# Beginning the output projection of a token mixer inside the last cell of its recurrence

## The edit

The recurrence's stage now also makes parts for the projection. In the last cell (5, v), after a unit's own work, ScalarE makes the high parts of tiles 0, 1, 2, 6, 7 and 3 and of two weight tiles, VectorE the low parts of tiles 0, 1, 2, 6, 7 and 3 and of the first weight tile; tile 4 follows behind the last unit, and tile 5 when the last pair is scaled. The projection's stage has no wait for the stage before it on all engines. It takes the token tiles in the order 0, 1, 2, 6, 7, 3, 4, 5, and the block sums of pair 2 stand in `first_pair` behind the products of the second tile (latent tokens) and of the third (context tokens, layer 0). The high parts of the weights and the squares move to other columns of the buffer `PB`, and pairs 0 and 1 use tiles 15 and 16 of it for their roots.

```diff
--- before.py
+++ after.py
@@ -747,22 +747,24 @@
...
-        def first_pair(eng, weights, out, src, parts, normed):
+        def first_pair(eng, weights, out, src, parts, normed, order=range(KT), after=None):
...
             halves = [weights[3](eng, j) for j in range(2)]
-            for k in range(KT):
-                eng.wait_ge(tile_high.sem, normed[0] + k + 1)
+            for x, k in enumerate(order):
+                eng.wait_ge(tile_high.sem, normed[0] + x + 1)
                 for j in range(2):
...
                         for a, e, w in parts(j):
-                            nc.tensor.matmul(out(j, w)[:, 0:e - a], halves[j][z][:, k * P:(k + 1) * P], src[1][0](k, a, e), start=(k == 0 and z == 0), stop=False)
+                            nc.tensor.matmul(out(j, w)[:, 0:e - a], halves[j][z][:, k * P:(k + 1) * P], src[1][0](k, a, e), start=(x == 0 and z == 0), stop=False)
+                if after is not None:
+                    after(eng, x)
             for j in range(2):
-                for k in range(KT):
+                for x, k in enumerate(order):
                     if j == 0:
-                        eng.wait_ge(tile_normed.sem, normed[1] + k + 1)
+                        eng.wait_ge(tile_normed.sem, normed[1] + x + 1)
                     for a, e, w in parts(j):
-                        mm = nc.tensor.matmul(out(j, w)[:, 0:e - a], halves[j][0][:, k * P:(k + 1) * P], src[1][1](k, a, e), start=False, stop=(k == KT - 1))
+                        mm = nc.tensor.matmul(out(j, w)[:, 0:e - a], halves[j][0][:, k * P:(k + 1) * P], src[1][1](k, a, e), start=False, stop=(x == KT - 1))
                 mm.then_inc(tile_used, 1)
@@ -949,7 +951,7 @@
...
-        def residual(name, src, gate, with_ctx, parts_at, squares, loaded_x=None, rows=None):
+        def residual(name, src, gate, with_ctx, parts_at, squares, loaded_x=None, rows=None, begun=None):
@@ -958,8 +960,7 @@
...
             parts = token_parts(with_ctx)
-            normed = tile_high.reserve(KT), tile_normed.reserve(KT)
-            weights = weight_parts(g0, KT)
+            normed, weights, order, after = begun or ((tile_high.reserve(KT), tile_normed.reserve(KT)), weight_parts(g0, KT), range(KT), None)
             split_high, split_low, passes, _ = weights
@@ -972,7 +973,7 @@
...
                     mm.then_inc(out_turned.sem, 1)
-                first_pair(eng, weights, lambda j, w: bank[2 * j + w], parts_at, lambda j: parts, normed)
+                first_pair(eng, weights, lambda j, w: bank[2 * j + w], parts_at, lambda j: parts, normed, order, after)
                 for j in range(2, KT):
@@ -985,9 +986,9 @@
...
             def sca(eng):
-                split_high(eng, 0)
-                split_high(eng, 1)
-                for k in range(KT):
+                for j in range(0 if begun else 2):
+                    split_high(eng, j)
+                for k in range(0 if begun else KT):
                     if rows:
@@ -999,9 +1000,9 @@
...
             def vec(eng):
-                split_low(eng, 0)
-                split_low(eng, 1)
-                for k in range(KT):
+                for j in range(0 if begun else 2):
+                    split_low(eng, j)
+                for k in range(0 if begun else KT):
                     eng.wait_ge(tile_high.sem, normed[0] + k + 1)
@@ -1019,7 +1020,7 @@
...
                     ins.then_inc(dve_freed.sem, 1)
-            stage(tensor=ten, scalar=sca, vector=vec)
+            stage(flowing=begun is not None, tensor=ten, scalar=sca, vector=vec)
@@ -1381,7 +1382,7 @@
...
-        def recurrence(l, need_ctx, moved, reload):
+        def recurrence(l, need_ctx, moved, reload, weights):
@@ -1443,6 +1444,12 @@
...
             last_tok = heads[-1][1]
+            b_hd = head_scaled.reserve(3)
+            normed = tile_high.reserve(KT), tile_normed.reserve(KT)
+            order_k = [0, 1, 2, 6, 7, 3, 4, 5]
+            head_work = lambda i, a, b: pt((15, 16, N_PT)[i], a, b)
+            TILE_HIGH = {(5, 0): (0,), (5, 1): (1,), (5, 2): (2, 6), (5, 3): (7, 3)}
+            TILE_LOW = {(5, 1): (0,), (5, 2): (1, 2), (5, 3): (6, 7), (5, 4): (3,)}
             HEAD_SQUARE = {(4, 2): 0, (5, 1): 1}
@@ -1520,27 +1527,30 @@
...
-                def head_sum(i, w):
-                    x = len(heads) * i + w
-                    a, b, _ = heads[w]
-                    if w == 0:
-                        eng.wait_ge(head_squared.sem, b_hs + i + 1)
-                    if x:
-                        eng.wait_ge(head_read.sem, b_hr + x)
-                    nc.tensor.matmul(bank[7][:, 0:b - a], blk, pt(i, a, b), start=True, stop=True).then_inc(head_summed.sem, 1)
                 scores(0)
...
                     if (c, v) in HEAD_SUM and HEAD_SUM[c, v][1] < len(heads):
-                        head_sum(*HEAD_SUM[c, v])
+                        head_sum_in(eng, *HEAD_SUM[c, v])
                     if u + 1 < n:
...
                         contribution(u + 1)
-                for w in range(len(heads)):
-                    head_sum(2, w)
+
+            def close(eng, x):
+                if 1 <= x < 1 + len(heads):
+                    head_sum_in(eng, 2, x - 1)
+
+            def head_sum_in(eng, i, w):
+                x = len(heads) * i + w
+                a, b, _ = heads[w]
+                if w == 0:
+                    eng.wait_ge(head_squared.sem, b_hs + i + 1)
+                if x:
+                    eng.wait_ge(head_read.sem, b_hr + x)
+                nc.tensor.matmul(bank[7][:, 0:b - a], blk, head_work(i, a, b), start=True, stop=True).then_inc(head_summed.sem, 1)
@@ -1618,16 +1628,20 @@
...
                     eng.wait_ge(out_copied.sem, b_oc + upto_w[(4 + i) * NC])
-                    nc.scalar.activation(pt(i, 0, last_tok), Hv[:, 3 + i, 0:last_tok], ACT.Square).then_inc(head_squared.sem, 1)
+                    nc.scalar.activation(head_work(i, 0, last_tok), Hv[:, 3 + i, 0:last_tok], ACT.Square).then_inc(head_squared.sem, 1)
...
                     eng.wait_ge(head_summed.sem, b_hm + x + 1)
-                    nc.scalar.activation(pt(i, a, b), bank[7][:, 0:b - a], ACT.Ln, bias=cn("eps", 0, 1), scale=1.0 / DH).then_inc(head_read.sem, 1)
+                    nc.scalar.activation(head_work(i, a, b), bank[7][:, 0:b - a], ACT.Ln, bias=cn("eps", 0, 1), scale=1.0 / DH).then_inc(head_read.sem, 1)
                     if w == len(heads) - 1:
                         eng.wait_ge(head_read.sem, b_hr + x + 1)
-                        nc.scalar.activation(pt(i, 0, last_tok), pt(i, 0, last_tok), ACT.Exp, scale=-0.5).then_inc(head_root.sem, 1)
+                        nc.scalar.activation(head_work(i, 0, last_tok), head_work(i, 0, last_tok), ACT.Exp, scale=-0.5).then_inc(head_root.sem, 1)
+                def make_high(k):
+                    if 3 <= k < 6:
+                        eng.wait_ge(head_scaled.sem, b_hd + k - 2)
+                    nc.scalar.copy(MIXED[1][0](k, 0, last_tok), Hv[:, k, 0:last_tok]).then_inc(tile_high.sem, 1)
                 nc.scalar.preload_act_table_set(LOG_EXP)
@@ -1687,9 +1701,15 @@
...
                         head_log(*HEAD_SUM[c, v])
+                    for k in TILE_HIGH.get((c, v), ()):
+                        make_high(k)
+                    if (c, v) in ((5, 4), (5, 5)):
+                        weights[0](eng, v - 4)
+                make_high(4)
                 head_square(2)
...
                     head_log(2, w)
+                make_high(5)
@@ -1792,8 +1812,14 @@
...
                     tile = Hv[:, 3 + i, 0:last_tok]
-                    V(eng, nc.vector.scalar_tensor_tensor(tile, tile, pr("hgn", l), pt(i, 0, last_tok), ALU.mult, ALU.mult))
-                    nc.vector.tensor_tensor(tile, tile, pt(T_G + i, 0, last_tok), ALU.mult)
+                    V(eng, nc.vector.scalar_tensor_tensor(tile, tile, pr("hgn", l), head_work(i, 0, last_tok), ALU.mult, ALU.mult))
+                    nc.vector.tensor_tensor(tile, tile, pt(T_G + i, 0, last_tok), ALU.mult).then_inc(head_scaled.sem, 1)
+
+                def tile_low(k):
+                    eng.wait_ge(tile_high.sem, normed[0] + order_k.index(k) + 1)
+                    if 3 <= k < 6:
+                        eng.wait_ge(head_scaled.sem, b_hd + k - 2)
+                    nc.vector.tensor_tensor(MIXED[1][1](k, 0, last_tok), Hv[:, k, 0:last_tok], MIXED[1][0](k, 0, last_tok).bitcast(F32), ALU.subtract).then_inc(tile_normed.sem, 1)
                 for x in range(2):
@@ -1860,9 +1886,17 @@
...
                         head_apply(HEAD_APPLY[c, v])
+                    for k in TILE_LOW.get((c, v), ()):
+                        tile_low(k)
+                    if (c, v) == (5, 5):
+                        weights[1](eng, 0)
                 take(n - 1)
+                weights[1](eng, 1)
+                tile_low(4)
                 head_apply(2)
+                tile_low(5)
             stage(tensor=ten, scalar=sca, vector=vec)
+            return normed, weights, order_k, close
@@ -2547,10 +2581,11 @@
...
```

(7 more changed lines are left out.)

## The computation

```python
def step(s, xs):                               # one chunk of the gated recurrence
    ...
    o = jnp.einsum('bhts,bhsv->bhtv', scores, vc) + jnp.einsum('bhtk,bhkv->bhtv', qc * jnp.exp(a), s)
    ...
# both directions are added, then
y_l = (_rmsnorm(o_l, norm_w) * jax.nn.silu(_heads(g_l, HG_DV))).reshape(g_l.shape).astype(dtype)
...
mix = jnp.concatenate([na, hg, cv], axis=-1)
...
x = x + m_lat[2] * jnp.einsum('btm,md->btd', mix, w_out[l])
if need_ctx:                                   # layer 0 only
    cx = cx + m_ctx[2] * jnp.einsum('btm,md->btd', mix_c, w_out[l])
```

## The kernel as it stood

| | before |
|---|---|
| median of 3 runs | 4107.25 us |
| profiled execution, its own time | 4097.74 us |
| profiled execution, span | 4095.9 us |
| TensorE busy | 3755.3 us (92%) |
| VectorE busy | 2400.5 us (59%) |
| ScalarE busy | 1796.5 us (44%) |
| layer 0, stretch 520 to 540 us (last cell): TensorE, VectorE, ScalarE busy | 20.00, 12.93, 11.30 us |
| layer 0, last pair from its square to its gate, starts of first and last instruction | 558.32, 564.85 us |
| layer 1, the same | 1516.23, 1521.19 us |

### Its profile

The page is one execution under the profiler, slowest core; times in us unless marked ns, Lnnn a source line. Parts: engine busy times, 40 slices in busy tenths (PEclk is TensorE's granted clock), DMA queues, the critical chain, the costliest instruction groups (busy, mean ns, idle before and its releaser), DMA issues.

```text
span 4095.9 us, 52824 instructions
## 1 busy us (share of the span) xinstructions
PE 3755.3 (92%) x19920; PEld 2895.2 (71%) x19920; DVE 2400.5 (59%) x3434; ACT 1796.5 (44%) x2906; POOL 294.5 (7%) x378
## 2 busy tenths in 40 slices
PE   8998787998999677999999998899999999889998
PEld 7885466666787445555787776688777878657877
DVE  7865845886875775887775326566333332464332
ACT  3335733887423753786322326522233222463222
POOL 0110001100210001000221000011000000000001
PEclk9999577999999758999999999999999999999999
DMA  7551013997554003997685320177323222302222
GB/s 271 181 159 52 2 52 105 350 369 274 191 189 130 1 32 109 348 362 271 220 270 188 108 93 21 58 249 235 120 94 123 93 98 98 149 17 90 95 93 77
DMA packets 165546, 618.37 MB, mean 151 GB/s; under 512 B 18316, under 2 KB 20917, under 8 KB 164165
## 3 DMA queue, kind: packets, MB, share of 16 engines
q1 hardware_dynamic: 118384, 433.15, 30.2%
q0 software_dynamic: 40672, 147.61, 11.5%
q10 hardware_dynamic: 6262, 34.45, 2.2%
HBM read 595.94 MB, written 16.31 MB: 149 GB/s over the span
## 4 chain that ended last, share of the span: by engine, by line
PE 84%; DVE 8%; ACT 5%; issue 2%; DMA 1%; ACTq 0%; SPq 0%; DVEq 0%; POOL 0%; POOLq 0%
PE psum L2212 23%; PE psum L2225 12%; PE psum L828 12%; PE psum L1980 8%; PE psum L913 5%; PE psum L1999 4%; PE psum L983 4%; PE psum L759 3%; PE psum L1201 1%; PE psum L1211 1%; PE psum L765 1%; DVE spare L1307 1%; PE psum L1479 1%; ACT PB L1263 1%; PE psum L1936 1%
## 5 line engine op out<-in xcount | busy, mean ns | idle before, releaser
L781 ACT CAST small_r<-ring 128x1024 fp32r<-128x1024 f32 x280 | 292.6, 1048 | 1127.2 <-PE psum L828 336.1
L785 DVE TENSOR_TENSOR ring_r<-ring,small_r 128x1024 fp32r<-128x1024 f32 x280 | 342.2, 1225 | 749.8 <-ACT small_r L781 749.5
L781 ACT CAST PB_r<-ring 128x1024 fp32r<-128x1024 f32 x328 | 340.8, 1051 | 537.3 <-PE psum L2212 327.9
L785 DVE TENSOR_TENSOR ring_r<-ring,PB_r 128x1024 fp32r<-128x1024 f32 x328 | 395.1, 1222 | 217.9 <-ACT PB_r L781 216.5
L2212 PE MATMUL psum<-H_r,ring_r 128*128 128x512 f32 x1344 | 335.2, 391 | 0.0
L2212 PE MATMUL psum<-H_r,small_r 128*128 128x512 f32 x1344 | 327.7, 396 | 0.0
L2212 PE MATMUL psum<-H_r,PB_r 128*128 128x512 f32 x1344 | 318.3, 389 | 0.0
L2212 PEld LDWEIGHTS psum<-H_r,small_r 128*128 128x128 f32 x1344 | 253.0, 188 | 60.8
L2212 PEld LDWEIGHTS psum<-H_r,ring_r 128*128 128x128 f32 x1344 | 252.2, 188 | 55.2
L2212 PEld LDWEIGHTS psum<-H_r,PB_r 128*128 128x128 f32 x1344 | 252.3, 188 | 53.2
L828 PE MATMUL psum<-H_r,small_r 128*128 128x512 f32 (+1 forms) x1040 | 275.3, 368 | 0.1
(11 more groups left out here) (397 smaller groups left out, 6971.5 us busy)
## 6 DMA issues: line engine op xcount, KB each, us to landing
ring<-wtile SPq DMA_DIRECT2D x800, 512.0 KB, 5.0
spare<-wmod POOLq DMA_DIRECT2D x97, 512.0 KB, 4.9
H<-wmod POOLq DMA_DIRECT2D x48, 512.0 KB, 4.6
PB<-wmod POOLq DMA_DIRECT2D x48, 512.0 KB, 4.5
X<-wmod POOLq DMA_DIRECT2D x47, 512.0 KB, 5.0
h_rows<-PB POOLq DMA_DIRECT2D x10, 512.0 KB, 3.6
PB<-wmod SPq DMA_DIRECT2D x4, 1024.0 KB, 15.4
PB<-wshift SPq DMA_DIRECT2D x4, 1024.0 KB, 17.5
```

What stands on the lines that cost most here:

```text
L781: nc.scalar.copy(high(j), slot(g0 + j)).then_inc(high_ready.sem, 1)
L785: nc.vector.tensor_tensor(low(g0 + j), slot(g0 + j), high(j).bitcast(F32), ALU.subtract).then_inc(low_ready.sem, 1)
```

## A guess before measuring

TensorE was taken to set the time at the handover to the projection, where it stood nearly idle. About 6 us saved in each layer, 12 together of 4107.25, gave 4095 us, between 4085 and 4104.

## On the chip

The kernel needs nearly the same time, 0.42% less.

The changed kernel took 4084.64 us, the median of 10 executions (4078.08 to 4099.37); the kernel before took 4101.6 us in the executions beside them (10, 4088.23 to 4112.65). The ratio is 0.9958, with a 95% interval of 0.9944 to 0.9972: 17 us less, with 11 to 23 us inside the interval.

The account below looks back on a forecast made before the run.

Parts of the forecast that it names:

- The holes: TensorE's gaps between last output and first projection product, 12.7 us (layer 0) and 9.9 (layer 1), shrink to 2.5 to 4.
- The last pair's chain: Last head pair's squares, sums, root and gates, some 8 us, run under seven tiles of projection products in both layers.
- The sums between the products: Last pair's sums, placed between projection products of other tiles, cost 1 to 2 us: 1 in layer 0, 1.5 in layer 1.
- The clock after the hole: TensorE's clock starts at 0.50 after the hole, as before; that penalty moves along and is not saved.
- The longer last cell in layer 0: Four token copies beside a head's logarithm and exponential, and one delayed low half, lengthen the recurrence's last cell by 2 us.
- the low half in front of a mask: In layer 0's last cell one low half waits for token copies in front of a mask; part of the 2 us price.
- The sum of 6 us in layer 0: 12.7 less 4 for the new hole, 2 for the cell and 1 for the sums leaves about 6 us.
- The sum of 6 us in layer 1: 9.9 less 2.8 and 1.5 leaves 5.6, say 6 us, at the handover to the output projection.
- the last one, from 12 us to a time and its range: Whole kernel: both layers together save 12 us of 4107.25, giving 4095 us, between 4085 and 4104.
- The way to the other side: Extra work delays last-cell masked scores beyond the holes' gain, last tile stalls TensorE at half clock: 4117 us; slower, chance 0.02.

Follow-up runs that it names:

- the reference: Executions of the unchanged kernel before, which ratios are taken against; mean 4101.7 us of 74.
- second trace: The changed kernel run and profiled once more with no edit; 4078.37 us in one execution.

## Afterwards

### Why the prediction was partly wrong

**What was predicted.** Two holes of TensorE at the handover to the output projection, one in each layer, would shrink from 12.7 and 9.9 us to about 4 and 2.8; some of it would be given back by the longer last cell and by the sums between products; 6 us would be left in each layer, 12 together, 4095 us with a range of 4085 to 4104, and a chance of 0.66 for a kernel faster by over 0.2%. The kernel was faster by over 0.2% (ratio 0.9958, 0.9944 to 0.9972), but the measured time of 4084.64 us is 0.4 us below the range.

**The main cause of the gain** is that the parts of six token tiles and of two weight tiles are made beside the last cell of the recurrence, so that TensorE no longer stands behind them and behind the last pair's chain. From the recurrence's last output to the first product of the third output tile the unchanged code took 32.6, 33.1, 34.1 and 33.0 us in layer 0 in four traces, and the changed code 25.4, 25.3, 25.9 and 25.9. In layer 1 it was 24.7, 23.9, 25.4 and 23.9 against 18.7 to 18.8 in four. That is 7.6 us (33.2 less 25.6) and 5.7 us (24.5 less 18.8). With the change in one layer alone the kernel ran at 0.9976 and 0.9982 of the time before, together the whole ratio. With the early parts taken out (in the one order of ScalarE's work that was tried) and the sums left between the products the same stretch was back at 32.9 and 25.0 us and the kernel at 0.9987. With the early parts kept and the sums back in front of the products it was 26.5 and 18.6 us and 0.997. The early parts carry it; the place of the sums is worth about 1 us in layer 0.

**The holes** (only the last addition and two low halves of weights would still stand between the last output and the first product): right. From the start of the last output they were 12.9 and 10.3 us before and 3.7 and 3.2 with the change, in the order named (a low half, the last addition, the other low half). The second half of pair 1's gate on VectorE stands there too, 0.96 us in layer 0, and was not named.

**The last pair's chain** (its squares, sums, root and gates would run unseen under seven tiles of products): right. Between the first product and the end of the low passes no wait of TensorE shows in either layer in the traces of the changed kernel.

**The sums between the products**, priced at 1 us in layer 0 and 1.5 in layer 1: from the first product to the first low pass it is 15.3 us against 13.2 in layer 0 and 10.5 against 9.3 in layer 1, means of four traces each. So layer 0 gave back 2.0 us and not 1, and its hole shrank by 9.6 us (13.5 less 3.9) and not by 8.7: the two misses cancel, and that is luck.

**The clock after the hole** (at half as before, so that nothing is saved on it): right in kind, a little worse in size. In layer 0 the clock was at half for the first 5.7 to 6.2 us of the products with the change and 3.8 to 5.4 us before; in layer 1 for 4.6 to 4.9 us against 3.5 to 5.2. What this costs is part of the 2.0 and 1.2 us above.

**The longer last cell in layer 0, priced at 2 us**: right in size, but it depends on the clock. At half clock throughout the cell is 23.4 us unchanged and 24.3 changed; at full clock it is 15.4 unchanged and 17.7 in two traces with the change (18.1 in a third, with a granted clock of 0.98). The first trace of each kernel would have given 4.7 us, which is wrong: the unchanged cell had full clock for 7.3 us of it and the changed one none. The windows of the two cells at full clock, first the unchanged kernel:

```profile
536.40:551.80 15.40, 14.19 (x265) 8.67 (x245) 7.21 (x20) 7.38 (x17) 0.00 (x0) 1.00 0.52 205
```

and the changed one:

```profile
536.80:554.50 17.70, 14.15 (x249) 8.66 (x245) 12.18 (x26) 13.52 (x25) 0.00 (x0) 1.00 0.46 179
```

TensorE does the same 14.2 us of work in both, while ScalarE goes from 7.4 to 13.5 us and VectorE from 7.2 to 12.2. The difference of 2.3 us is what TensorE waits. Its waits in the two windows (us in total, times, longest), unchanged and changed:

```profile
PE psum L1516 <- DVE H L1776: 1.1, 2, 0.6
PE psum L1523 <- DVE H L1796: 3.4, 4, 1.7
```

Both lines are the output product that waits for VectorE. In the longest wait VectorE had itself waited 1.12 us for a ScalarE copy, made a low half, and only then come to the mask and to this addition, as the prediction said of the low half in front of a mask. At half clock the same waits are 0.4 and 1.3 us, which is the 0.9 us there.

**The sum of 6 us in layer 0** is borne out: all four stretches together are 56.4 us unchanged and 49.7 changed at half clock (6.7 less), 49.5 and about 43.5 at full clock (6.0 less).

**The sum of 6 us in layer 1** is borne out from the last output on (5.7 us). For the stretch with the last cell in it, no pair of traces at one clock shows it. The unchanged code took 44.3 and 44.9 us in the traces at half clock and 36.8 and 36.9 at full clock; the changed code took 36.5 us in each of four traces, all with the clock up for the cell's first 5 us and down for the rest. Against the fast pair hardly anything is gained. What the changed code would take with its last cell at one clock no run showed, except with the sums in front: 38.2 us at half clock, 6 to 7 less than the unchanged code there.

**The step that failed is the last one, from 12 us to a time and its range**: "Together 12 us of 4107.25" and "between 4085 and 4104". It took one median of three executions as the base and treated the stretches outside the handover as fixed. The same kernel's median was 4101.6 us over ten executions, 5.7 us lower, and copies of the same program ran at 4091.6 and 4096.9 us. Of the 10.4 us by which 4095 missed, the base is thus about 5.7; the rest is that the measured difference is 17 us (11 to 23) and not 12. The 12 us themselves are not refuted: executions of the old kernel outside the reference and those of the changed one were 8.5 us apart (4.5 to 12.4), side by side 9.1 (3.4 to 14.7), and the local stretches of four traces each average 53.6 less 45.1 in layer 0 and 40.7 less 36.5 in layer 1, together 12.8 us. So of the 17 us that were measured, an estimated 8 to 13 are the change, and most of the rest is what a copy of the old program also showed, at a slightly higher granted clock (0.935 against 0.933). Why it was granted stays open.

**The way to the other side** (the extra work stretches the last cells by more than the holes give back, and the last tile stalls TensorE) did not come about: the cell's price was 0.9 to 2.3 us in layer 0 at equal clock, against 9.6 us that the hole gave, and the last tile stalled nothing.

### What to carry to other kernels

- When several short chains stand in front of a busy engine at a stage's end, move the work that needs nothing from the last step into the stage before. Shortening the hole alone is not enough: with the parts made late the hole was 5.6 us instead of 12.9, and the waits came back between the products.
- Before a difference between two traces is explained, compare the granted clock of the same stretch, and look for the same code elsewhere, unchanged. An untouched layer differed by 4 to 7 us here, as much as the change brings in one.
- Where a few tenths of a per cent are at stake, time a copy of the old kernel beside the new one, and compare their mean granted clocks. An identical copy came out at 0.9967.

### What was not expected of the hardware

TensorE's clock stood at half (1.2 GHz) through the last cell in layer 0 although the engine was busy 23.0 of 23.4 us, and at full (2.4 GHz) in other executions of the same instructions, in which the cell took 15.4 us. In the first products the starts of the pairs of 512 and 256 columns are 0.64 us apart at half clock and 0.35 at full. The Trainium skill, on the page "TensorE: Matmul & The Clock Gate", section "What's actually happening", says that the clock knows just these two levels and that the same kernel meets the slow one for differing numbers of matmuls from run to run, at a cost below 1% of a typical kernel's span; this case agrees on the two levels and on the scatter from run to run, with 7 us (56.4 and 49.5) between executions of layer 0's unchanged last cell and handover. What the slow level costs over the whole span this does not bound: the granted clock averaged 0.93 to 0.94 over an execution.

In layer 1 the clock had risen before the last cell in seven traces. It fell again inside the cell in all four with the whole change in that layer, and in none of the other three (two unchanged, one with the parts made late). The changed kernel's last cell in its second trace, in three windows:

```profile
1481.10:1486.00 4.90, 3.57 (x58) 2.19 (x56) 3.75 (x10) 3.29 (x9) 0.00 (x0) 1.00 0.72 246
1486.00:1492.00 6.00, 6.00 (x76) 3.09 (x76) 0.88 (x2) 2.96 (x7) 0.00 (x0) 0.52 0.76 326
1492.00:1498.80 6.80, 6.41 (x63) 3.67 (x65) 5.47 (x14) 4.24 (x8) 0.00 (x0) 0.50 0.00 0
```

The copy of the kernel before:

```profile
1502.20:1507.00 4.80, 3.47 (x58) 2.11 (x56) 3.07 (x9) 2.61 (x7) 0.00 (x0) 1.00 0.71 241
1507.00:1511.00 4.00, 4.00 (x77) 2.28 (x77) 0.88 (x4) 1.83 (x4) 0.00 (x0) 1.00 1.08 467
```

TensorE's 58 matmuls of the first 4.8 us stand at the same times in both, and then the clock falls in one and not in the other. Whether the change brings this about or chance was not settled. It costs the changed layer 1 up to the 4.8 us by which its last cell (17.7 us) is longer than the unchanged one at full clock (12.9).
